# Down products of an expert unit behind the gate and up products of the next unit

**Trace summary.** The page is one execution under the profiler, slowest core; times in us unless marked ns, Lnnn a source line. Parts: engine busy times, 40 slices in busy tenths (PEclk is TensorE's granted clock), DMA queues, the critical chain, the costliest instruction groups (busy, mean ns, idle before and its releaser), DMA issues.

```text
span 2978.5 us, 39004 instructions; the slowest of 8 cores (2905.5 to 2978.5 us)
## 1 busy us (share of the span) xinstructions
PE 1800.6 (60%) x12942; PEld 1204.3 (40%) x12942; DVE 1161.2 (39%) x2002; ACT 567.9 (19%) x1057; POOL 818.2 (27%) x1092
## 2 busy tenths in 40 slices
PE   2663444414565564643455599986488888888830
PEld 1431333313242433332344244454366666666620
DVE  2499999511343242421111244445322222222233
ACT  1210011211222222221111122211022222222210
POOL 1101111102434342420112111043544444444300
PEclk8785555555787787866666799997799999999975
DMA  9339999977889887756998543156999889898558
GB/s 156 96 45 168 166 164 163 164 181 181 152 142 181 105 152 117 138 86 157 224 222 193 64 45 32 17 185 157 178 191 186 146 153 184 163 182 158 115 184 288
DMA packets 226890, 445.32 MB, mean 150 GB/s; under 512 B 119410, under 2 KB 139314, under 8 KB 214201
## 3 DMA queue, kind: packets, MB, share of 16 engines
q0 software_dynamic: 140528, 152.95, 31.6%
q10 hardware_dynamic: 4976, 143.46, 26.2%
q1 hardware_dynamic: 81193, 146.43, 18.7%
HBM read 637.92 MB, written 216.66 MB: 287 GB/s over the span
## 4 chain that ended last, share of the span: by engine, by line
PE 38%; DMA 17%; DVE 12%; POOL 9%; issue 8%; SPq 7%; another core or an unknown queue 5%; ACT 3%; DVEq 1%; POOLq 0%; ACTq 0%
PE psum L1972 7%; PE psum L1548 6%; PE psum L1956 5%; PE psum L1954 5%; DMA arena<-cache_k 4%; PE psum L1555 3%; DVE arena L840 2%; DMA arena<-cmv 2%; DMA arena<-xin 2%; SPq L1141 2%; DMA arena<-x1s 2%; PE psum L683 2%; POOL arena L1090 2%; DMA vwp<-arena 2%
## 5 line engine op out<-in xcount | busy, mean ns | idle before, releaser
L840 DVE SCALAR_TENSOR_TENSOR arena<-arena 128x2048 f32<-128x2048 f32 x240 | 302.7, 1309 | 0.0
L1972 PE MATMUL psum<-arena 128*128 128x512 bf16 x768 | 213.0, 425 | 40.4 <-DVE arena L2025 34.5
L2025 DVE TENSOR_TENSOR arena<-psum,arena 128x256 bf16<-128x256 f32 x192 | 79.9, 424 | 359.0 <-ACT arena L1999 322.9
L1548 PE MATMUL psum<-arena 128*128 128x512 bf16 (+1 forms) x960 | 191.9, 344 | 32.4 <-DMA arena<-w_mem_proj 32.3
L1915 POOL DMA_INDIRECT ypair<-arena x96 | 97.0, 1010 | 389.8 <-DVE arena L2034 296.9
L1954 PE MATMUL psum<-arena 128*128 128x256 bf16 x1536 | 200.6, 274 | 0.9 <-DVE arena L2041 0.9
L1956 PE MATMUL psum<-arena 128*128 128x256 bf16 x1536 | 199.9, 273 | 0.0
L1178 PE MATMUL psum<-arena 128*128 128x128 bf16 (+1 forms) x272 | 29.7, 240 | 247.7 <-ACT arena L1282 225.5
L1341 DVE SCALAR_TENSOR_TENSOR arena<-psum,arena 128x128 f32<-128x128 f32 (+1 forms) x272 | 76.6, 343 | 257.8 <-POOL arena L1090 220.6
L1162 PE MATMUL psum<-arena 128*128 128x512 bf16 (+1 forms) x544 | 162.7, 453 | 22.8 <-DMA arena<-w_in 17.9
L1434 PE MATMUL psum<-arena 128*128 128x128 f32 x448 | 96.2, 377 | 121.5 <-DMA arena<-cache_k 117.1
(11 more groups left out here) (289 smaller groups left out, 3369.3 us busy)
## 6 DMA issues: line engine op xcount, KB each, us to landing
kws<-cache_k ACTq DMA_DIRECT2D x16, 4088.0 KB, 42.9
vws<-cache_v ACTq DMA_DIRECT2D x16, 4088.0 KB, 39.2
arena<-w_eg POOLq DMA_DIRECT2D x32, 1024.0 KB
arena<-w_eu POOLq DMA_DIRECT2D x32, 1024.0 KB
arena<-w_ed POOLq DMA_DIRECT2D x32, 1024.0 KB
arena<-xin SPq DMA_DIRECT2D x32, 512.0 KB, 5.0
arena<-cache_k SPq DMA_DIRECT2D x16, 1024.0 KB, 11.2
arena<-cache_v SPq DMA_DIRECT2D x16, 1024.0 KB, 11.8
```

Source lines behind the costliest of these rows:

```text
L840: e.scalar_tensor_tensor(out=dst, in0=src, scalar=convw[:, j, i:i + 1], in1=dst, op0=ALU.mult, op1=ALU.add).then_inc(dve_done.sem, 1)
L1548: ins = e.matmul(out=bank(br_)[:, 0:n], lhsT=wj[sl][:, k, br_ * 128:(br_ + 1) * 128], rhs=hT[:, k, t0:t0 + n], start=(k == 0), stop=(k == 7))
L1972: ins = e.matmul(out=bank(6 + half), lhsT=hid[u % 2][:, c, s * 128:(s + 1) * 128], rhs=wd[sl][:, c, half * 512:(half + 1) * 512], start=(c ...
L2025: e.tensor_tensor(out=hid[u % 2][:, c, :], in0=bank(2 + c)[:, CAP:2 * CAP], in1=sgt[(u * 4 + c) % 2], op=ALU.mult).then_inc(dve_done.sem, 1)
```

**Old kernel.**

| what | value |
|---|---|
| median of three runs | 2967.43 us |
| the profiled execution | 2980.08 us |
| its span (core 3, the slowest) | 2978.5 us |
| spans of the 8 cores | 2905.5 to 2978.5 us |
| PE busy, share of the span | 1800.6 us, 60% |
| zeroing of the gather buffers, ahead of the first gather | from 2113.13 us |
| last scatter of the expert stage issued | 2859.4 us |
| weights of an own unit | 3 DMAs of 1024.0 KB |
| mean granted clock of PE, share of full speed | 0.770 |

**Reference program.**

```python
def hier_moe(h, lw):
    ...
    gates = jnp.einsum('nk,nke->ne', w, jax.nn.one_hot(expert_ids, N_EXPERTS, dtype=jnp.float32)).astype(h.dtype)
    y = jnp.zeros_like(h)
    for e in range(N_EXPERTS):
        hid = jax.nn.silu(h @ lw['w_expert_gate'][e]) * (h @ lw['w_expert_up'][e])
        y = y + gates[:, e:e + 1] * (hid @ lw['w_expert_down'][e])
    return y
```

**Change tried.** PE does the down products of unit u - 1 after the gate and up products of unit u and the transposes of unit u + 1; the last unit's down products come after the loop. ACT and DVE move the scaling of the output rows in the same way. GpSimd's code is unchanged, and so are all buffers.

```diff
--- before.py
+++ after.py
@@ -1940,39 +1940,48 @@
         def pe_moe(e):
             pe_xgt(e, 0)
             for u in range(NU):
-                sl = u % NRING
-                e.wait_ge(we_in[sl].sem, at["we", u])
-                e.wait_ge(act_done.sem, at["xgT act", u])
-                e.wait_ge(dve_done.sem, at["xgT dve", u])
-                for c in range(4):
-                    if u > 0:
-                        e.wait_ge(dve_done.sem, at["hid", u - 1, c])
-                    b = bank(2 + c)
-
-                    cc = slice(c * 128, (c + 1) * 128) if UNITS[u][0] == "own" else ss_(c, 128, 4)
-                    for k in range(8):
-                        e.matmul(out=b[:, 0:CAP], lhsT=wg[sl][:, k, cc], rhs=xgT[u % 2][:, k, :], start=(k == 0), stop=(k == 7))
-                    for k in range(8):
-                        ins = e.matmul(out=b[:, CAP:2 * CAP], lhsT=wu[sl][:, k, cc], rhs=xgT[u % 2][:, k, :],
-                                       start=False, stop=(k == 7), skip_group_check=True)
-                    ins.then_inc(pe_done.sem, 1)
-                    at.mark(pe_done, "gate up", u, c)
+                pe_gate_up(e, u)
                 if u + 1 < NU:
                     pe_xgt(e, u + 1)
-                for s in range(2):
-                    for half in range(2):
-                        e.wait_ge(dve_done.sem, at["hid", u, 3])
-                        if s == 1 or u > 0:
-                            before = (u, 0) if s == 1 else (u - 1, 1)
-                            if half == 0:
-                                e.wait_ge(act_done.sem, at[("y row act",) + before])
-                            else:
-                                e.wait_ge(dve_done.sem, at[("y row dve",) + before])
-                        for c in range(4):
-                            ins = e.matmul(out=bank(6 + half), lhsT=hid[u % 2][:, c, s * 128:(s + 1) * 128], rhs=wd[sl][:, c, half * 512:(half + 1) * 512],
-                                           start=(c == 0), stop=(c == 3))
-                        ins.then_inc(pe_done.sem, 1)
-                        at.mark(pe_done, "down", u, s, half)
+                if u > 0:
+                    pe_down(e, u - 1)
+            pe_down(e, NU - 1)
+
+        def pe_gate_up(e, u):
+            sl = u % NRING
+            e.wait_ge(we_in[sl].sem, at["we", u])
+            e.wait_ge(act_done.sem, at["xgT act", u])
+            e.wait_ge(dve_done.sem, at["xgT dve", u])
+            for c in range(4):
+                if u > 0:
+                    e.wait_ge(dve_done.sem, at["hid", u - 1, c])
+                b = bank(2 + c)
+
+                cc = slice(c * 128, (c + 1) * 128) if UNITS[u][0] == "own" else ss_(c, 128, 4)
+                for k in range(8):
+                    e.matmul(out=b[:, 0:CAP], lhsT=wg[sl][:, k, cc], rhs=xgT[u % 2][:, k, :], start=(k == 0), stop=(k == 7))
+                for k in range(8):
+                    ins = e.matmul(out=b[:, CAP:2 * CAP], lhsT=wu[sl][:, k, cc], rhs=xgT[u % 2][:, k, :],
+                                   start=False, stop=(k == 7), skip_group_check=True)
+                ins.then_inc(pe_done.sem, 1)
+                at.mark(pe_done, "gate up", u, c)
+
+        def pe_down(e, u):
+            sl = u % NRING
+            for s in range(2):
+                for half in range(2):
+                    e.wait_ge(dve_done.sem, at["hid", u, 3])
+                    if s == 1 or u > 0:
+                        before = (u, 0) if s == 1 else (u - 1, 1)
+                        if half == 0:
+                            e.wait_ge(act_done.sem, at[("y row act",) + before])
+                        else:
+                            e.wait_ge(dve_done.sem, at[("y row dve",) + before])
+                    for c in range(4):
+                        ins = e.matmul(out=bank(6 + half), lhsT=hid[u % 2][:, c, s * 128:(s + 1) * 128], rhs=wd[sl][:, c, half * 512:(half + 1) * 512],
+                                       start=(c == 0), stop=(c == 3))
+                    ins.then_inc(pe_done.sem, 1)
+                    at.mark(pe_done, "down", u, s, half)
 
         def pe_xgt(e, u):
             for s in range(2):
@@ -2000,13 +2009,18 @@
                     at.mark(act_done, "silu", u, c)
                 if u + 1 < NU:
                     act_xgt(e, u + 1)
-                for s in range(2):
-                    b = (u % 2) * 2 + s
-                    e.wait_ge(pe_done.sem, at["down", u, s, 0])
-                    if u >= 2:
-                        e.wait_ge(yp_out[b].sem, at["yp out", u - 2, s])
-                    e.activation(out=orow[b][:, 0:512], in_=bank(6), func=AF.Copy, scale=gate[:, col(u, s):col(u, s) + 1]).then_inc(act_done.sem, 1)
-                    at.mark(act_done, "y row act", u, s)
+                if u > 0:
+                    act_row(e, u - 1)
+            act_row(e, NU - 1)
+
+        def act_row(e, u):
+            for s in range(2):
+                b = (u % 2) * 2 + s
+                e.wait_ge(pe_done.sem, at["down", u, s, 0])
+                if u >= 2:
+                    e.wait_ge(yp_out[b].sem, at["yp out", u - 2, s])
+                e.activation(out=orow[b][:, 0:512], in_=bank(6), func=AF.Copy, scale=gate[:, col(u, s):col(u, s) + 1]).then_inc(act_done.sem, 1)
+                at.mark(act_done, "y row act", u, s)
 
         def act_xgt(e, u):
             e.wait_ge(pe_done.sem, at["xg tr", u, 0])
@@ -2026,13 +2040,18 @@
                     at.mark(dve_done, "hid", u, c)
                 if u + 1 < NU:
                     dve_xgt(e, u + 1)
-                for s in range(2):
-                    b = (u % 2) * 2 + s
-                    e.wait_ge(pe_done.sem, at["down", u, s, 1])
-                    if u >= 2:
-                        e.wait_ge(yp_out[b].sem, at["yp out", u - 2, s])
-                    e.tensor_scalar(out=orow[b][:, 512:1024], in0=bank(7), scalar1=gate[:, col(u, s):col(u, s) + 1], scalar2=None, op0=ALU.mult).then_inc(dve_done.sem, 1)
-                    at.mark(dve_done, "y row dve", u, s)
+                if u > 0:
+                    dve_row(e, u - 1)
+            dve_row(e, NU - 1)
+
+        def dve_row(e, u):
+            for s in range(2):
+                b = (u % 2) * 2 + s
+                e.wait_ge(pe_done.sem, at["down", u, s, 1])
+                if u >= 2:
+                    e.wait_ge(yp_out[b].sem, at["yp out", u - 2, s])
+                e.tensor_scalar(out=orow[b][:, 512:1024], in0=bank(7), scalar1=gate[:, col(u, s):col(u, s) + 1], scalar2=None, op0=ALU.mult).then_inc(dve_done.sem, 1)
+                at.mark(dve_done, "y row dve", u, s)
 
         def dve_xgt(e, u):
             e.wait_ge(pe_done.sem, at["xg tr", u, 1])
```

**After the run.** Slower: a run takes 2.4% more time than it did.

With the change the kernel takes 3039.64 us (median of 4 runs, 3036.41 to 3048.63) against 2970.14 us before. The ratio is 1.0235, with a 95% interval of 1.0191 to 1.028: about 70 us slower. Medians are of all runs; ratios and their intervals leave out the runs in which the cores of one die (0 to 3 or 4 to 7) ran slower than the others at a lower clock.

A forecast was written before the change was run, and what follows sets the result against it. Two close limits were seen in the expert stage, PE at about 85 and DMA at 88 of 100 us. Gather waits of +75 us less 40 us gained on PE gave about +35 us: 3000 us, range 2925 to 3065 us.

The forecast's parts named there:

- The gain on PE: First down product of a unit no longer waits for its last hidden block: 33.1 us, 40 us with the slower start.
- The mechanism of the loss: GpSimd's queue: scatter waits one unit longer, so gathers behind 3 x 1024 KB of weights keep one unit's lead, not two.
- The size of the loss: Expert stage: PE waits for tokens after expert loads, 27 loads at about 2.8 us, an estimated 75 us.
- 16.3 us of weights: GpSimd's queue: 3 x 1024 KB ahead of a gather take 16.3 us at 193 GB/s.
- some 3 us of scattered rows: GpSimd's queue: scattered output rows go ahead of the gather too, some 3 us.
- 14 us of lead: Gather issue to its transposes: one unit, about 14 us, where it was two units, about 28 us.
- longer waits there: PE after two expert loads in a row: waits of more than some 3 us for tokens.
- The weights, as forecast, were in time: Weight loads go out one unit later but keep some three units of lead and should be in time.
- The strongest rival: Gathers land in time because the queue drains in overflow units; the 40 us gain remains, 2927 us; no separate chance given.

**Why the prediction was right in its direction and too small.**

The main cause of the measured +70 us is the late token gather. GpSimd issues the scatter of a unit, the weights of a later one and the gather of another in a fixed order, the scatter waits for output rows that the change moved one unit back, and so the gather lost one of its two units of lead (26.7 to 34.9 us from issue to use on core 3 before, 13.5 to 24.8 us on core 0 with the change, from the sixth unit on). PE then waited 144.9 us for gathers in 27 places on the slowest core. Gathering one unit earlier, with everything else of the change left in, took the kernel from 3039.64 to 2950.92 us (from 1.0235 to 0.9894 of the kernel before beside it); gathering one unit later, with nothing else changed in the kernel before, took it from 2981.96 to 3070.48 us (1.031).

**The gain on PE: right on the core that was read, about half of it elsewhere.** The forecast was 40 us, because the down products no longer wait for the last hidden block. On core 3 a slot without a wait fell from 12.65 to 11.80 us, which over 47 slots is 40 us; on cores 4 to 7 it was 12.29 us before, which makes it 23 us. With the gathers one unit earlier, the kernel was 31 us (18 to 44) faster than before, but only cores with the stalls described below gained. On the others the stage took 637 to 644 us against 636 to 649: with PE's slots shorter, waits for gathers rose to some 63 to 67 us from 40 to 51. What the prediction left out here is that a gain on PE shows only where the gathers land in time.

**The mechanism of the loss: right.** One unit less of lead for a gather that stands behind 3 x 1024 KB of weights in GpSimd's one queue. After two expert loads in a row gathers took 25.4 us to land, after an overflow load 4.4 us. The Trainium skill, in "DMA: Bandwidth & Descriptors", section "SWDGE vs HWDGE vs iDMA", states that a single queue is allocated for all DMAs issued from GpSimd; this trace agrees, with the 25.4 and 4.4 us. Letting the gather pass one weight load, in the changed kernel, brought it to 2967.77 us.

**The size of the loss: wrong, and this is the step that failed.** The prediction put "27 loads at about 2.8 us", 75 us. There were 27 waits, but of 5.4 us each (144.9 / 27). The 2.8 us is not worked out there: its own terms, 16.3 us of weights and some 3 us of scattered rows ahead of the gather against 14 us of lead, leave 5.3 us, and 27 times that is 143 us. The term that was too small by measurement is the time for the weights. Behind 16 of the loads, with no earlier expert load in the queue, the lead was the forecast one (13.8 to 13.9 us), but the 3 x 1024 KB landed 19.9 to 24.1 us after the first of them was issued, not 16.3, and the gather 17.8 to 22.6 us after its own issue; PE waited 4.2 to 9.0 us, 110.5 us in all. The other 11 gathers stand behind two loads in a row. The prediction expected longer waits there; the gathers did take longer, 25.4 to 28.4 us, but the waits were the shortest, 1.5 to 4.9 us, because the wait just before had stretched their lead to 22.9 to 24.8 us. Why weights with no other load ahead of them took up to 24 us stays open.

Missing altogether was the restart behind a wait. 744.8 us of stage less 47 slots of 11.80 and 144.9 of waits leaves 45 us. In 21 of the 27 slots with a wait the mean granted clock is 0.76 to 0.91; they take 2.2 us beyond 11.80 and the wait, and PE is busy for 13.6 us in them, where it is for 11.6 in a slot without a wait. In the 6 others the clock stays at 1.00 and 0.2 us is left over. So the 45 us go with the clock. The Trainium skill, in "TensorE: Matmul & The Clock Gate", section "What's actually happening", states that an idle PE goes back to half its rate; the trace agrees for one wait of 8 us, with 1.00 ahead of it and 0.50 behind it. So the gross loss was some 190 us, not 75.

**What was not in the sum: 16 stalls that no longer cost anything.** On core 3, the slowest of the profiled execution before, every slot in which GpSimd issued an overflow unit's weights took 19.4 us instead of 12.6, for silu started some 7 us late and PE's transposes stretched from 1.15 to about 6 us; cores 0 to 2 had such stalls too, cores 4 to 7 none. With the change the cores that had stalls (there 4 to 7) were no slower than those without: stages of 730 to 744 against 741 to 753 us. The two errors offset each other, which is why a loss of 190 us shows as 70. The account for the 47 slots, from core 3 of before to core 0 of after: 701.4 us, less 16 x 6.8 = 109 for the stalls, less 40 for the shorter slots, plus 190, is 742 us; 744.8 was measured. (The 190 is itself taken from the 744.8; what the sum tests is that 701.4 us less stalls and shorter slots, 552 us, is 47 slots of 11.80, 555 us.) That the stalls hang on the overflow loads was tested: left out of the kernel before, these took the stalls with them on all eight cores, and the time fell to 2938.47 us, by a ratio of 0.9876. Against that the change costs 1.0235 / 0.9876 = 1.036, an estimated 107 us. The stages of cores 4 to 7, which had no stalls before, say the same: their median went from 641 to 740 us. Why the stalls cost nothing behind the change is in part argued: they fall where PE would wait for the gather anyway. The changed kernel's trace supports it: on cores 0 to 3 all 16 slots with an overflow load have a gather wait, on cores 4 to 7 only 2 to 12 of them do, and the 16 slots add up to much the same, 266 to 328 us and 269 to 308 us.

**The weights, as forecast, were in time.** In the changed kernel PE has no wait for a weight load in the stage on any of the 8 cores. With the change and earlier gathers they were issued as late as with the change alone, and the kernel was faster than before.

The strongest rival, that the gathers would still land in time and leave 2927 us, fell; the kernel with gathers put one unit earlier, 2950.92 us, is what it comes to when more of them do.

**What to carry to other kernels.**

Before work is put off on one engine, write down which DMA issues wait for its result and what stands behind them in the same issuing order: the lead of every later issue shrinks by as much. Then compare that lead with the time from issue to landing that a trace shows for such a load, not with the transfer's size over a mean rate: here 3 MB landed in 19.9 to 24.1 us, not 16.3. A software pipeline is shifted as a whole, prefetches included: here `gather_x(u + 2)` had to become `gather_x(u + 3)`.

**What the runs showed of the hardware.**

The loads of overflow units stall engines and their signals on some cores. They are indirect DMAs issued by GpSimd, nearly all of whose rows are out of bounds here (27 expert loads of 3.1 MB and 4224 token rows of 2 KB in and 4 KB out account for some 111 of the 113.5 MB that its queue moved in the stage). In one such slot of core 3 before, GpSimd began the first of them at 2517.08, ACT had its last release at 2517.7 and its next at 2526.2, although PE's products for it were on record by 2520; the DMA share was 1.01 from 2518 to 2526. On that core it happened with all 16 of these loads, for about 8 us each, and PE's own transposes took 5.6 to 6.2 us instead of 1.15 in the same 16 slots; on core 6, without stalls, they took 1.15 us there too.

In the one execution of each kernel that was traced, the cores that have it are the four of one die: 0 to 3 in the kernel before, 4 to 7 in the changed one and in the three experiments that keep these loads, none (but for one wait of 2.7 us) where they are left out. It is not the kernel alone that picks them: in its traced execution the kernel before has its longer spans on cores 0 to 3, but in all 19 of its runs beside the experiments cores 4 to 7 were the longer four (medians of four compared). What blocks the engines and signals, and what picks the cores, stays open. It matters for reading a profile: of the eight cores that run one program, the stage took 636 us on one and 701 on another.
